# Weight products of an encoder's mixing and queries: one 32-bit matmul or three 16-bit ones

## The chip, the cores and the metric

The kernel runs on one core of a Trainium2 chip. A core has TensorE (PE, matmuls; PEld is its weight load), VectorE (DVE), ScalarE (ACT), GpSimd (POOL) and SyncE (SP, which here only issues transfers), each with its own instruction stream, and 16 DMA engines. The metric is the device time of one execution in microseconds (us).

## The reference

One layer of an encoder is applied to two groups of tokens with the same weights: a long sequence of 512 tokens (A in the kernel, four tiles of 128) and a short one of 256 (B, two tiles). All arrays are 32-bit.

```python
h = rms_norm(x, norm_mix)
aq, ak, av, mq, mk, mv, mo, gates = split(h @ w_in)      # 1024 -> 7 * 512 + 16
att = diff_attention(rope(aq), rope(ak), av, lam)        # 4 heads
att = rms_norm(att, attn_gain) * (1 - lam_init)
mem = mlstm_mixer(mq, mk, mv, mo, gates + bias, conv_w, mlstm_gain)   # conv, two scans
x = x + concat(att, mem) @ w_out                         # 1024 -> 1024
xn = rms_norm(x, norm_ffn)
q = xn @ peer_wq                                         # 1024 -> 8 heads * 256
s1, s2 = q's halves @ subkeys                            # top 16 of each, then of the pairs
x = x + sum_k gelu(xn @ u[k]) * g[k] * v[k]              # 128 experts a token of 16384
x = x + (p @ ple_w_proj) * sigmoid(rms_norm(x) @ ple_w_gate)
y = rms_norm(x, norm_final)
```

The change concerns the products with `w_in`, `w_out` and `peer_wq`.

## The kernel before

Each engine has a program of its own, written out by hand, that it runs in order; semaphores tie the programs together. B goes first, then A. For each sequence the stages are: norm and transpose (`norm`, `hT`, the activations with features on partitions); gate rows; projections of the blocks mq, mk, mv, mo (`project`); six slots for B or twelve for A (`mixing_slots`), in which the blocks aq, ak, av are projected piece by piece between the matmuls of the scans; attention (`attend`); the output projection (`mix_out`, `catT` holds the transposed concatenation); norm and queries (`queries`, 16 groups h, each followed by its scores). Then the experts' up loop (L999, L1011) and down loop (L1044) run over all tokens, and a tail adds the last gate.

The weights come in 13 blocks of 1024 rows by 512 columns for each sequence: seven of `w_in`, two of `w_out`, four of `peer_wq` (`PER_SEQ` = 13). SP loads each block as 2 MB of 32-bit numbers (`load_block`, L524) into one of two buffers of `W` once PE has read the block before the last. In the blocks mq and mk, and in the queries, the weights are the stationary operand and the activations stream (256 columns for B, 512 for A); in the others the activations are stationary and 512 weight columns stream. A product over 1024 features is eight matmuls (`contract`, L740; the slots' pieces are L844 and L854). The 32-bit matmuls are recorded as two each.

While A is being mixed, DVE has background work: the search of B's best experts and the dot products of B's tokens with rows that POOL gathers from `peer_u` (L1709). `plan_mixing` deals it out in numbers to the slots ("slot"), attention ("att"), the output projection ("cat", "out") and the queries ("wq"); DVE's program calls `fill` at these points. The gathers go through POOL's queue.

The up and down loops already work on pairs of bf16 numbers whose sum stands for a 32-bit one, with three matmuls for each product. For that, A's normalised activations are split by one instruction on ACT (L1246) and one on DVE (L1620) during A's queries, and those of B in the same manner elsewhere.

The lines that the steps below touch: L1093 (ACT copies transposed activations), L1214 and L1218 (ACT copies the concatenation, with the gains as scales), L1464 and L1466 (DVE convolution), L1511 (DVE: weights of the scan from PE's L808), L1519 (DVE: the scan's results from PE's L819), L1551 (DVE: maxima of attention scores), L1598 (DVE adds the output projection to x), L1681 (DVE, search), L1161 and L1163 (ACT copies of a slot's product).

## Time and profile before

| | |
|---|---|
| time, median of 3 runs | 2391.12 us (2390.58 to 2400.83) |
| span of the profiled execution | 2395.4 us (the page gives no other time of it) |
| busy: PE, DVE, ACT, POOL | 94%, 75%, 33%, 32% |
| B: to its first slot, slots, attention, output, queries | 88.5, 58.1, 28.4, 35.4, 62.9 us |
| A: gates and projections, slots, attention, output, queries | 128.1, 139.6, 52.6, 78.9, 130.5 us |
| up and down loops, then the tail | 1449.0, then 143.4 us |

The stages were cut at the instructions that begin them, so each ends where the next begins on PE. Busy time of different engines overlaps; where an engine is not the one that the others wait for, its idle time is free.

### The profile page before, as it was taken

The page shows a single profiled execution, that of the slowest core. Times are in us where ns is not written, and L with a number is a line of the kernel's source. Part 1 is how long each engine was busy: PE and PEld are TensorE (multiplying, and loading weights), DVE is VectorE, ACT ScalarE, POOL GpSimd, SP SyncE. Part 2 cuts the span into 40 slices and gives each one's busy share as a digit, 9 for nine tenths or more (in the row PEclk, how much of TensorE's full clock was granted, in tenths as well). Part 3 has the DMA queues.
Part 4 walks back from the last instruction along what each step waited for, and adds up shares of the span by engine and source line. Part 5 has one row for each costly group of instructions (what it writes and reads, how often), then busy time and mean ns, then how long its engine had stood idle before and what let it go on. Part 6 is the DMA issues. An engine that isn't in the chain of part 4 may idle for free.

```text
span 2395.4 us, 27328 instructions
## 1 busy us (share of the span) xinstructions
PE 2252.4 (94%) x9992; PEld 1122.7 (47%) x9992; DVE 1795.5 (75%) x3557; ACT 789.7 (33%) x1223; POOL 768.1 (32%) x617
## 2 busy tenths in 40 slices
PE   7989999987989889999999999869999999999897
PEld 5446644545445435445455454324444444444443
DVE  3350088778846689999999987678988898888373
ACT  4241112117121224454454444323223333233203
POOL 0000101110737203323233344444444445444150
PEclk9989999999999999999999999989999999999998
DMA  5323413213869647878888899999999999999271
GB/s 175 140 81 133 147 71 123 80 62 123 296 247 371 240 154 261 310 277 297 290 300 295 288 364 352 376 388 389 389 389 388 389 388 387 388 384 332 92 237 53
DMA packets 244053, 625.41 MB, mean 261 GB/s; under 512 B 18640, under 2 KB 84560, under 8 KB 232656
## 3 DMA queue, kind: packets, MB, share of 16 engines
q1 hardware_dynamic: 146544, 275.49, 32.6%
q0 software_dynamic: 75776, 274.76, 31.3%
q10 hardware_dynamic: 21600, 73.41, 7.7%
q8 instruction: 80, 1.31, 0.2%
q14 instruction: 53, 0.43, 0.1%
HBM read 547.05 MB, written 76.55 MB: 260 GB/s over the span
## 4 chain that ended last, share of the span: by engine, by line
PE 58%; DVE 30%; DMA 6%; issue 2%; ACT 1%; POOL 1%; SPq 1%; DVEq 0%; ACTq 0%
PE ps L1044 28%; PE ps L740 21%; DVE arena L1709 6%; DVE arena L1608 5%; DVE arena L1789 3%; PE ps L844 3%; DMA arena<-peer_u,pk 3%; DVE pk L1632 2%; DVE pk L1629 2%; DVE arena L1785 1%; DVE arena L1786 1%; PE ps L999 1%; DVE pk L1631 1%; POOL arena L677 1%; DVE arena L1630 1%
## 5 line engine op out<-in xcount | busy, mean ns | idle before, releaser
L999 PE MATMUL ps<-arena 128*128 128x512 bf16 x3072 | 681.9, 381 | 24.7 <-DVE arena L1608 17.6
L1044 PE MATMUL ps<-arena 128*128 128x512 bf16 x3072 | 665.9, 380 | 19.3 <-DVE arena L1815 19.3
L677 POOL DMA_INDIRECT arena<-peer_u,pk x256 | 363.3, 1419 | 642.5 <-DVE pk L1709 578.5
L740 PE MATMUL ps<-arena 128*128 128x512 f32 (+2 forms) x1552 | 551.0, 512 | 6.0 <-DMA arena<-peer_wq 2.3
L677 POOL DMA_INDIRECT arena<-peer_v,pk x256 | 357.3, 1396 | 430.5 <-DVE arena L1724 400.5
L1044 PEld LDWEIGHTS ps<-arena 128*128 128x128 bf16 x3072 | 301.2, 98 | 384.1 <-issue 23.4
L999 PEld LDWEIGHTS ps<-arena 128*128 128x128 bf16 x3072 | 298.3, 98 | 379.8 <-DVE arena L1608 23.3
L740 PEld LDWEIGHTS ps<-arena 128*128 128x128 f32 x1552 | 284.2, 192 | 250.5 <-issue 238.0
L1709 DVE CUSTOM_DVE_ANT_0 arena<-arena 128x1024 f32<-128x1024 f32 x256 | 309.3, 1220 | 114.5 <-DMA arena<-peer_u,pk 113.0
L1724 DVE SCALAR_TENSOR_TENSOR arena<-arena,pk 128x1024 f32<-128x1024 f32 x256 | 328.1, 1282 | 79.4 <-DMA arena<-peer_v,pk 72.4
L1365 ACT ACTIVATE arena<-arena 128x1024 bf16<-128x1024 f32 x128 | 134.6, 1054 | 447.6 <-PE ps L1044 234.6
L1327 ACT ACTIVATE arena<-ps 128x512 f32<-128x512 f32 x128 | 76.4, 597 | 309.8 <-PE ps L999 279.5
L1608 DVE TENSOR_TENSOR arena<-arena 128x1024 bf16<-128x1024 f32 x128 | 156.1, 1220 | 17.6 <-ACT arena L1258 17.4
L1820 DVE TENSOR_TENSOR arena<-arena 128x1024 bf16<-128x1024 f32 x128 | 155.7, 1218 | 0.0
L1258 ACT ACTIVATE arena<-arena 128x1024 bf16<-128x1024 f32 x128 | 135.5, 1060 | 53.4 <-ACT arena L1327 24.7
L1338 ACT ACTIVATE arena<-ps 128x512 f32<-128x512 f32 x128 | 126.2, 1090 | 30.7 <-PE ps L1011 27.8
L660 POOL TENSOR_SCALAR_AFFINE_SELECT arena<-arena 128x128 f32<-128x128 f32 x48 | 18.0, 392 | 322.1 <-ACT arena L1140 321.6
L844 PE MATMUL ps<-arena 128*128 128x512 f32 x216 | 103.0, 598 | 1.5 <-issue 1.5
L1815 DVE TENSOR_TENSOR arena<-arena 128x512 bf16<-128x512 f32 x128 | 87.7, 686 | 19.7 <-ACT arena L1370 18.5
L1810 DVE TENSOR_TENSOR arena<-arena 128x512 f32<-128x512 f32 x128 | 87.4, 684 | 0.0
L1789 DVE TENSOR_TENSOR arena<-arena,pk 128x1024 bf16<-128x1024 bf16 x128 | 82.3, 684 | 0.0
L1370 ACT ACTIVATE arena<-arena 128x512 bf16<-128x512 f32 x128 | 78.3, 613 | 7.2 <-DVE arena L1810 7.2
(180 smaller groups left out, 1601.9 us busy)
## 6 DMA issues: line engine op xcount, KB each, us to landing
arena<-uT SPq DMA_DIRECT2D x128, 512.0 KB, 5.4
arena<-peer_v SPq DMA_DIRECT2D x64, 1024.0 KB, 16.7
scr_gelu<-arena ACTq DMA_DIRECT2D x128, 256.0 KB, 5.2
scr_gates<-arena ACTq DMA_DIRECT2D x16, 2048.0 KB, 11.5
arena<-scr_gelu SPq DMA_DIRECT2D x64, 512.0 KB, 12.6
arena<-scr_gates SPq DMA_DIRECT2D x32, 1024.0 KB, 17.7
arena<-w_in SPq DMA_DIRECT2D x14, 2048.0 KB, 7.9
arena<-peer_wq SPq DMA_DIRECT2D x8, 2048.0 KB, 11.3
```

Of the source, the lines that this page charges most:

```text
L677: g.indirect_dma_start(out=u_rows[place], out_offset=None, in_=peer_u if r < NS * NSLOT else peer_v, in_offset=bass.IndirectOffsetOnAxis(a ...
L740: mm = nc.tensor.matmul(out, lhs(c), rhs(c), start=(c == 0), stop=(c == n - 1))
L844: nc.tensor.matmul(ps[:, 6 + grp % 2, :], hT[s][:, c, t * P:(t + 1) * P], W[:, n % 2, c, :], start=(c == 0), stop=False)
L999: mm = nc.tensor.matmul(ps[:, n % 2, :], w[n % 4][:, c, :], x[:, c, :], start=(c == 0 and w is uh and x is xh), stop=(c == DC - 1 and w is ...
L1044: mm = nc.tensor.matmul(ps[:, 2 * t + half, :], abf[b][:, pa, k, t * P:(t + 1) * P], vbf[b][:, pv, k, half * 512:half * 512 + 512], start= ...
L1258: a.activation(uh[n % 4], uf[:, n % 4].rearrange("p (c n) -> p c n", c=DC), ACT.Copy).then_inc(uh_done, 1)
L1365: a.activation(vbf[b][:, 0, k], vf[b][:, k], ACT.Copy).then_inc(vh_done, 1)
L1608: v.tensor_tensor(ul[n % 4], x, uh[n % 4], ALU.subtract).then_inc(u_split, 1)
L1709: v.tensor_tensor_reduce(x, x, xn[:, i], 1.0, 0.0, ALU.mult, ALU.add, dots[:, i, k:k + 1]).then_inc(row_used, 1)
L1724: v.scalar_tensor_tensor(x, u_rows[place], coef[:, i, k:k + 1], x, ALU.mult, ALU.add).then_inc(row_used, 1)
L1789: v.tensor_tensor(units[:, 2 + part], units[:, 1], over_keys(gT[:, part]), ALU.mult).then_inc(oh_ready, 1)
L1820: v.tensor_tensor(vbf[b][:, 1, k], vf[b][:, k], vbf[b][:, 0, k], ALU.subtract).then_inc(vl_done, 1)
```

## The change

The 32-bit operands of the products with `w_in`, `w_out` and `peer_wq` (and with the gate weights) become pairs: hi, the number rounded to bf16, and lo, the rest rounded to bf16. `contract3` makes each product of three bf16 matmuls, hi with hi, hi with lo, lo with hi.

For B each weight block is loaded in two halves of 1 MB into three raw buffers (`load_raw`). ACT casts a half to hi (`cast_w`), DVE subtracts to get lo (`split_w`), both into `Ws`, which lies where `W` lay; SP then stores the 2 MB of halves to DRAM (`store_block`, `scr_w`). A loads its 13 blocks from `scr_w` already split. Where casts and splits stand in ACT's and DVE's programs is written out by hand. The gains of attention and mixer, formerly scales of the copies into `catT`, are folded into the split of `w_out`. Activations: ACT writes hi where it copied before (`norm_halves`; the copies into `catT`), DVE subtracts lo from the same place in PSUM (`low_parts`, `low_cat`). A's halves for the up loop are the same ones, so L1246 and L1620 go. The dots dealt to "cat" are spread over "cat" 0, 1 and 2; some semaphores become common to both sequences; POOL's `pads("A")` now waits for the last split of B and comes after `scores_out("B")`.

```diff
         at["att", m] = []
-    at["cat", 0] = take(dots, 6) + [("scale", 1, 0)] + take(dots, 6)
+    at["cat", 0] = take(dots, 4) + [("scale", 1, 0)]
     for g in range(2 * TILES["A"]):
+        if 1 <= g < TILES["A"]:
+            at["cat", g] = take(dots, 4 if g < 3 else 0)
         at["out", g] = take(dots, (4, 4, 4, 4, 4, 4, 2, 0)[g])
     for q in range(2 * PH):
...
         def _(sp):
+            def load_raw(n, part):
+                b = 2 * n + part
+                if b >= 3:
+                    sp.wait_ge(w_split, b - 2)
+                sp.dma_start(raw[b % 3], w_source(n).rearrange("(c p) n -> p c n", p=P)[:, 4 * part:4 * part + 4],
+                             ).then_inc(raw_ready[b % 3], 16)
+
+            def store_block(n):
+                sp.wait_ge(w_split, 2 * (n + 1))
+                sp.dma_start(scr_w[n], W[:, n % 2].rearrange("p c n -> p (c n)")).then_inc(w_stored[n % 2], 16)
+
             def load_block(n):
-                if n >= 2:
-                    sp.wait_ge(*block_read(n - 2))
-                sp.dma_start(W[:, n % 2], w_source(n).rearrange("(c p) n -> p c n", p=P)).then_inc(w_ready[n % 2], 16)
+                sp.wait_ge(*block_read(n - 2))
+                src = scr_w[n - PER_SEQ].rearrange("p (c n) -> p c n", c=DC) if n < 2 * PER_SEQ else \
+                    w_source(n).rearrange("(c p) n -> p c n", p=P)
+                sp.dma_start(W[:, n % 2], src).then_inc(w_ready[n % 2], 16)
...
-            def wait_block(n):
-                pe.wait_ge(w_ready[n % 2], 16 * (n // 2 + 1))
+            PASSES = ((0, 0), (0, 1), (1, 0))
+
+            def wait_block(n, c=0):
+
+                if n >= PER_SEQ:
+                    if c == 0:
+                        pe.wait_ge(w_ready[n % 2], 16 * ((n - PER_SEQ) // 2 + 1))
+                elif c % 4 == 0:
+                    pe.wait_ge(w_split, 2 * n + c // 4 + 1)
+
+            def contract3(out, lhs, rhs, block=None, lo=0, hi=DC):
+                for c in range(lo, hi):
+                    if block is not None:
+                        wait_block(block, c)
+                    for a, b in PASSES:
+                        mm = nc.tensor.matmul(out, lhs(a, c), rhs(b, c), start=(c == 0 and a + b == 0),
+                                              stop=(c == DC - 1 and a == 1))
...
                     n = w_index(s, i)
-                    if t == 0:
-                        wait_block(n)
+                    block = n if t == 0 else None
                     if slot >= 2:
                         pe.wait_ge(q["proj_copied"], grp - 1)
+
+                    def piece(lo, hi):
+                        return contract3(ps[:, 6 + grp % 2, :], lambda a, c: hT[s][:, a, c, t * P:(t + 1) * P],
+                                         lambda b, c: Ws[n % 2][:, b, c, :], block, lo, hi)
+
                     done = 0
                     for e, (kind, h, j) in enumerate(between):
                         share = DC * (e + 1) // (len(between) + 1)
-                        for c in range(done, share):
-                            nc.tensor.matmul(ps[:, 6 + grp % 2, :], hT[s][:, c, t * P:(t + 1) * P], W[:, n % 2, c, :],
-                                             start=(c == 0), stop=False)
+                        if share > done:
+                            piece(done, share)
                         done = share
                         if kind == "bc":
                             broadcast(h)
...
+                    a.activation(into[:, 0, 4 * half:4 * half + 4, t * P:(t + 1) * P],
+                                 ps[:, half, :].rearrange("p (c n) -> p c n", c=4), ACT.Copy).then_inc(N["hi"], 1)
+
+            def cast_w(n):
+
+                if n >= 2:
+                    act.wait_ge(*block_read(n - 2))
+                    act.wait_ge(w_stored[n % 2], 16 * (n // 2))
+                out_proj = NIN <= n < NIN + 2
+                if n == NIN:
+                    act.wait_ge(consts_ready, 16 * 4)
+                    act.wait_ge(lam_done, 1)
+                for part in range(2):
+                    b = 2 * n + part
+                    act.wait_ge(raw_ready[b % 3], 16 * (b // 3 + 1))
+                    if out_proj:
+                        for c in range(4):
+                            ins = a.activation(Ws[n % 2][:, 0, 4 * part + c], raw[b % 3][:, c], ACT.Copy,
+                                               scale=again08 if part == 0 else mgain[:, c:c + 1])
+                    else:
+                        ins = a.activation(Ws[n % 2][:, 0, 4 * part:4 * part + 4], raw[b % 3], ACT.Copy)
...
                         qk_copy(slot - 1)
+                    if s == "B" and slot % 2 == 1:
+                        cast_w(6 + slot // 2)
                     fill("slot", slot)
...
+                        act.wait_ge(q["ctrans"], ONCE["ctrans"] * (s == "A") + 2 * t + k + 1)
+                        a.activation(catT[s][:, 0, H * k:H * k + H, t * P:(t + 1) * P],
+                                     ps[:, 6 * (t % 2) + k, :].rearrange("p (c n) -> p c n", c=4), ACT.Copy).then_inc(q["cat_hi"], 1)
+                if s == "B":
...
-                norm_copies(k, nt, hT[s])
+                norm_halves(k, nt, hF[s])
+                if s == "B":
+                    cast_w(NIN + 3)
                 for h in range(2 * PH):
...
-                        a.activation(xh, hT[s], ACT.Copy).then_inc(x_split, 1)
+                    if s == "B" and h in (3, 7):
+                        cast_w(NIN + 4 + h // 4)
                     if h == 2 * PH - 2 and s == "A":
...
-            norm_copies("mixB", 2, hT["B"])
+            act.wait_ge(gw_ready, 32)
+            a.activation(gw[:, 0].rearrange("p c k n -> p (c k n)"), gw_raw, ACT.Copy).then_inc(gw_split, 1)
+            norm_halves("mixB", 2, hT["B"])
+            cast_w(0)
+            cast_w(1)
             norm("mixA", range(4), junk, 16)
             grp = take_projection("B", 0, 0)
-            norm_copies("mixA", 4, hT["A"])
+            norm_halves("mixA", 4, hT["A"])
+            cast_w(2)
             forget("B")
             act.wait_ge(lam_part, 2)
             a.activation(lexp, lsum, ACT.Exp).then_inc(lam_part, 1)
             for i in range(1, 3):
                 grp = take_projection("B", i, grp)
+                cast_w(i + 2)
             columns("B")
             grp = take_projection("B", 3, grp)
...
 
+            def low_parts(k, i):
+                into = {"mixB": hT["B"], "mixA": hT["A"], "ffnB": hF["B"], "ffnA": hF["A"]}[k]
+                for half in range(2):
+                    dve.wait_ge(N["hi"], norms_before(k, "hi") + 2 * i + half + 1)
+                    at = (slice(None), slice(4 * half, 4 * half + 4), slice(i * P, (i + 1) * P))
+                    v.tensor_tensor(into[:, 1][at], ps[:, half, :].rearrange("p (c n) -> p c n", c=4), into[:, 0][at],
+                                    ALU.subtract).then_inc(N["hT"], 1)
+
+            def split_w(n):
+
+                for part in range(2):
+                    b = 2 * n + part
+                    dve.wait_ge(w_hi, b + 1)
+                    if NIN <= n < NIN + 2:
+                        for c in range(4):
+                            ins = v.scalar_tensor_tensor(Ws[n % 2][:, 1, 4 * part + c], raw[b % 3][:, c],
+                                                         again08 if part == 0 else mgain[:, c:c + 1],
+                                                         Ws[n % 2][:, 0, 4 * part + c], ALU.mult, ALU.subtract)
+                    else:
+                        ins = v.tensor_tensor(Ws[n % 2][:, 1, 4 * part:4 * part + 4], raw[b % 3],
+                                              Ws[n % 2][:, 0, 4 * part:4 * part + 4], ALU.subtract)
+                    ins.then_inc(w_split, 1)
...
                             mlstm_out(h, j)
+                    if s == "B" and slot % 2 == 1:
+                        split_w(6 + slot // 2)
                     fill("slot", slot)
...
+
+                def low_cat(t):
+                    for k in range(2):
+                        dve.wait_ge(q["cat_hi"], ONCE["cat_hi"] * (s == "A") + 2 * t + k + 1)
+                        at = (slice(None), slice(H * k, H * k + H), slice(t * P, (t + 1) * P))
+                        v.tensor_tensor(catT[s][:, 1][at], ps[:, 6 * (t % 2) + k, :].rearrange("p (c n) -> p c n", c=4),
+                                        catT[s][:, 0][at], ALU.subtract).then_inc(q["cat_done"], 1)
+
+                low_cat(0)
+                low_cat(1)
                 fill("cat", 0)
                 for g in range(2 * nt):
                     i, t = divmod(g, nt)
+                    if 1 <= g and g + 1 < nt:
+                        low_cat(g + 1)
+                        fill("cat", g)
+                    if g == nt and s == "B":
+                        split_w(NIN + 2)
                     dve.wait_ge(q["out_done"], g + 1)
...
+                    if i >= 2:
+                        low_parts(k, i - 2)
+                for i in range(nt - 2, nt):
+                    low_parts(k, i)
+                if s == "B":
+                    for n in range(NIN + 3, PER_SEQ):
+                        split_w(n)
...
             norm("mixB", range(4, 6), wbc, 1, hn)
+            dve.wait_ge(gw_split, 1)
+            v.tensor_tensor(gw[:, 1].rearrange("p c k n -> p (c k n)"), gw_raw, gw[:, 0].rearrange("p c k n -> p (c k n)"),
+                            ALU.subtract).then_inc(gw_split, 1)
+            for i in range(2):
+                low_parts("mixB", i)
+            split_w(0)
             gate_rows("B")
+            split_w(1)
             norm("mixA", range(4), wbc, 1, hn)
+            split_w(2)
...
             for c in range(H):
                 convolve("B", c)
+            split_w(3)
             scans("B")
             dve.wait_ge(lam_part, 3)
             v.tensor_scalar(nlam, lexp[:, 1:2], lexp[:, 0:1], LAM_INIT, ALU.subtract, ALU.subtract).then_inc(lam_done, 1)
             for c in range(H, 2 * H):
                 convolve("B", c)
+            split_w(4)
+            split_w(5)
             mixing_slots("B", nothing)
             attend("B", nothing)
             mix_out("B", nothing)
```

Instructions move on three engines. The first place is DVE's program for B between the last part of the convolution and the weighted maxima of the first scan slot (L1511 before, L1635 after; `arena` is the SBUF array, `ps` PSUM, `small` a table of scalars). Before:

```order
L1464 TENSOR_SCALAR arena<-arena,small 128x256
L1466 SCALAR_TENSOR_TENSOR arena<-arena,small 128x256 x4
L1511 SCALAR_TENSOR_TENSOR arena<-ps,arena 128x256
L1511 SCALAR_TENSOR_TENSOR arena<-ps,arena 128x128 x2
L1511 SCALAR_TENSOR_TENSOR arena<-ps,arena 128x256
L1497 TENSOR_TENSOR arena<-arena,small 128x64
L1498 TENSOR_TENSOR arena<-arena,small 128x64
L1499 TENSOR_TENSOR arena<-arena,small 128x64
```

With the change:

```order
L1588 TENSOR_SCALAR arena<-arena,small 128x256
L1590 SCALAR_TENSOR_TENSOR arena<-arena,small 128x256 x4
L1553 TENSOR_TENSOR arena<-arena 128x2048 x4
L1635 SCALAR_TENSOR_TENSOR arena<-ps,arena 128x256
L1635 SCALAR_TENSOR_TENSOR arena<-ps,arena 128x128 x2
L1635 SCALAR_TENSOR_TENSOR arena<-ps,arena 128x256
L1621 TENSOR_TENSOR arena<-arena,small 128x64
L1622 TENSOR_TENSOR arena<-arena,small 128x64
L1623 TENSOR_TENSOR arena<-arena,small 128x64
```

Four subtractions of 128x2048 (blocks 4 and 5) now stand between the convolution and the maxima.

The second place is ACT's program for B from the last slots to the first exponentials of attention (L1179 before, L1270 after; L1163 and L1252 copy a slot's product). Before:

```order
L1163 ACTIVATE arena<-ps 128x512
L1145 ACTIVATE arena<-ps 128x4x128
L1140 ACTIVATE arena<-ps,small 128x256
L1140 ACTIVATE arena<-ps,small 128x128 x2
L1140 ACTIVATE arena<-ps,small 128x256
L1163 ACTIVATE arena<-ps 128x512
L1179 ACTIVATE arena,small<-ps,small 128x256 x4
```

With the change:

```order
L1234 ACTIVATE arena<-ps 128x4x128
L1172 ACTIVATE arena<-arena,small 128x512 x8
L1252 ACTIVATE arena<-ps 128x512
L1234 ACTIVATE arena<-ps 128x4x128
L1229 ACTIVATE arena<-ps,small 128x256
L1229 ACTIVATE arena<-ps,small 128x128 x2
L1229 ACTIVATE arena<-ps,small 128x256
L1252 ACTIVATE arena<-ps 128x512
L1172 ACTIVATE arena<-arena,small 128x512 x8
L1270 ACTIVATE arena,small<-ps,small 128x256 x4
```

Two groups of eight scaled casts (blocks 7 and 8) have come in, the second right before the exponentials.

The third place is SP's queue from B's output projection to the first loads for A, which held only loads. Before:

```order
L524 DMA arena<-w_out 128x8x512 x2
L557 DMA arena<-norm_ffn 128x1024
L560 DMA arena<-subkeysT 128x2048
L524 DMA arena<-peer_wq 128x8x512 x4
L524 DMA arena<-w_in 128x8x512 x7
```

With the change:

```order
L536 DMA arena<-w_out 128x4x512
L536 DMA arena<-peer_wq 128x4x512
L541 DMA scr_w<-arena 128x4096
L536 DMA arena<-peer_wq 128x4x512 x2
L541 DMA scr_w<-arena 128x4096
L598 DMA arena<-norm_ffn 128x1024
L601 DMA arena<-subkeysT 128x2048
L536 DMA arena<-peer_wq 128x4x512 x2
L541 DMA scr_w<-arena 128x4096
```

The loads of half-blocks (128x4x512) now alternate with the stores of whole split blocks (128x4096).

## Rows read from the trace of the kernel before

**Rows 1.** The page, busy time by engine, its share of the span, instructions.

```profile
PE 2252.4 (94%) x9992; PEld 1122.7 (47%) x9992; DVE 1795.5 (75%) x3557; ACT 789.7 (33%) x1223; POOL 768.1 (32%) x617
```

**Rows 2.** Windows: stretch, its length, busy us of each engine, granted PE clock, DMA share, GB/s.

```profile
0.00:88.50 88.50, 73.42 (x277) 47.49 (x277) 32.59 (x74) 33.85 (x64) 4.51 (x22) 1.00 0.47 166
88.50:146.60 58.10, 57.23 (x192) 30.09 (x193) 23.21 (x104) 11.92 (x27) 4.46 (x16) 1.00 0.30 109
146.60:175.00 28.40, 18.69 (x97) 13.49 (x98) 18.07 (x56) 18.78 (x73) 0.22 (x3) 0.76 0.21 75
...
210.40:273.30 62.90, 62.84 (x320) 55.94 (x320) 0.00 (x0) 11.90 (x31) 10.37 (x14) 1.00 0.38 130
273.30:401.40 128.10, 126.44 (x301) 53.26 (x300) 98.75 (x338) 23.95 (x36) 1.45 (x2) 1.00 0.24 87
401.40:541.00 139.60, 128.36 (x429) 64.48 (x428) 100.10 (x377) 24.76 (x53) 26.26 (x46) 0.99 0.26 89
...
593.60:672.50 78.90, 67.98 (x192) 35.01 (x192) 64.08 (x113) 18.25 (x44) 44.75 (x34) 0.91 0.81 285
672.50:803.00 130.50, 127.88 (x392) 64.48 (x393) 70.73 (x107) 24.51 (x35) 80.19 (x69) 0.99 0.82 300
```

**Rows 3.** The chain of waits: start, duration, what, records in the piece.

```profile
45.90 27.55 PE ps L740 x96
...
225.85 3.46 PE ps L740 x16
...
273.39 13.87 PE ps L740 x32
...
658.24 14.16 DMA arena<-peer_wq
...
688.20 0.89 PE ps L947 x8
689.09 6.87 PE ps L740 x16
...
1514.46 10.37 PE ps L999 x48
```

**Rows 4.** PE's instruction groups by shape: records, busy us, mean ns, idle before.

```profile
L1011 PE MATMUL ps<-arena 128*128 128x128 bf16 x1024 | 69.2, 218 | 8.9 <-DVE arena L1789 8.9
```

**Rows 5.** The same view for ACT and DVE, over the whole span.

```profile
L1246 ACT ACTIVATE arena<-arena 128x4096 bf16<-128x4096 f32 x1 | 3.6, 3609 | 0.0
...
L1466 DVE SCALAR_TENSOR_TENSOR arena<-arena,small 128x512 f32<-128x512 f32 x32 | 24.1, 752 | 1.1
...
L1598 DVE TENSOR_TENSOR arena<-ps,arena 128x512 f32<-128x512 f32 x12 | 8.3, 688 | 28.1 <-PE ps L740 28.1
...
L1620 DVE TENSOR_TENSOR arena<-arena 128x4096 bf16<-128x4096 f32 x1 | 4.4, 4420 | 0.0
```

**Rows 6.** The chain of waits, around B's first maximum, then in A's slots.

```profile
147.43 0.70 DVE small L1551
...
510.32 1.14 PE ps L808 x2
...
520.51 2.08 PE ps L808 x2
```

**Rows 7.** DVE's waits, 290 to 401.4 us, then 401.4 to 541: releaser, us, times, longest.

```profile
DVE arena L1464 <- ACT arena L1104: 10.4, 2, 7.3
...
DVE arena L1511 <- PE ps L808: 16.1, 9, 5.0
DVE small L1519 <- PE ps L819: 14.3, 12, 2.4
```

**Rows 8.** DVE's waits, 593 to 803 us.

```profile
DVE arena L1709 <- DMA arena<-peer_u,pk: 70.0, 45, 25.0
```

**Rows 9.** Windows in A's queries, as in rows 2.

```profile
710.00:720.00 10.00, 10.00 (x37) 5.43 (x36) 6.19 (x9) 1.79 (x3) 8.78 (x6) 1.00 1.04 413
720.00:730.00 10.00, 10.00 (x32) 4.98 (x31) 7.45 (x12) 1.79 (x3) 8.18 (x8) 1.00 0.93 332
```

More of the change, by code:

```diff
@@ L194 @@
 EARLY = dots_at(MIX_PLAN, [("slot", i) for i in range(3 * TILES["A"])])
-LATER = [("cat", 0)] + [("out", g) for g in range(2 * TILES["A"])]
+LATER = [("cat", t) for t in range(TILES["A"])] + [("out", g) for g in range(2 * TILES["A"])]
 WIDE = EARLY + dots_at(MIX_PLAN, LATER + [("wq", q) for q in range(12)])
@@ L852, in mixing_slots @@
                             weighted_sums(h, j)
-                    for c in range(done, DC):
-                        mm = nc.tensor.matmul(ps[:, 6 + grp % 2, :], hT[s][:, c, t * P:(t + 1) * P], W[:, n % 2, c, :],
-                                              start=(c == 0), stop=(c == DC - 1))
-                    mm.then_inc(q["proj_done"], 1)
+                    piece(done, DC).then_inc(q["proj_done"], 1)
                     if 1 <= slot <= 2 * nt:
@@ L1445, in norm @@
                         scaled(k, tiles, i - 1, gain, loads, into)
+                    if i >= 2 and k == "mixA":
+                        low_parts(k, i - 2)
+                if k == "mixA":
+                    low_parts(k, len(tiles) - 1)
             def gate_rows(s):
```

169 lines of the change are left out of this document (99 added, 70 removed).

## The prediction

> **What bounds the kernel now.** I read the page's busy shares first: PE is busy for 94% of the span, DVE for 75% [rows 1]. An average over stages with different limits does not say what a cheaper matmul is worth, so next came the windows, one for each stage of the program [rows 2]. Up to 803 us they show three kinds of stage: PE full and DVE nearly idle (the short sequence's queries, 210 to 273 us: PE 62.84 of 62.90, DVE 0.00); PE full and DVE nearly as full (the long sequence's projections, 273 to 401 us: DVE 98.75 of 128.10); PE full beside DMA queues near their top (the long queries, 672 to 803 us: DMA share 0.82, 300 GB/s). From 803 us on come the expert loops, which the change leaves as they are but for the small splitting of activations; the tail keeps its 32-bit matmuls. So what is won or lost before 803 us passes through to the end. Third came the instruction groups by shape, then the chain of waits for what one matmul really takes, then the waits of DVE and PE.
>
> **The price of a product.** In the chain eight 32-bit matmuls of 512 columns, recorded as sixteen, take 6.87 us, 859 ns each; eight of 256 columns take 3.46 us, 432 ns each; 48 bf16 matmuls of 512 columns take 10.37 us, 216 ns each [rows 3]. Three bf16 passes at 512 columns are 648 ns, 211 ns less. At 256 columns no bf16 row exists. From above it is 216 ns (a price as for 512 columns), from below the 68 ns that a 128-column bf16 matmul with a weight load of its own takes (1024 in 69.2 us [rows 4]). I take half of 216, 108 ns, since 32-bit goes from 859 to 432 with the columns; three passes are 324 ns, 108 ns less. Affected are 528 products of 512 columns (112 for the short sequence B, 416 for the long sequence A), 192 of 256 columns (all in B) and the gates (16 in each). PE's saving is 528 x 0.211 = 111.6, 192 x 0.108 = 20.7 and about 5 for the gates: 137 us, of which B has 46 and A has 91.
>
> **Sequence B: it pays for the splitting.** Each of 13 weight blocks gets two casts of 128x2048 on ACT and two subtractions of 128x2048 on DVE. The trace has both forms at 4096 elements: 3609 ns (L1246) and 4420 ns (L1620) [rows 5]; half and a little fixed cost give 1.9 and 2.28 us, so 50 us of ACT and 59 us of DVE. Both engines have the room in B by their sums (DVE 32.59 of 88.5 us, then 23.21 of 58.1 [rows 2]); what counts is where the splits stand in the order.
> - *To the first slot (0 to 88.5 us).* PE saves 4 x 3.5 us on the blocks and about 2 on the gates. Against it, splits 0 to 5 (27 us of DVE) and twelve low parts at the 688 ns of L1598 (8 us) go into a DVE that was idle 56 us, but splits 4 and 5 stand between the last convolution and the first slot's maxima. Worked along the order, the second block's products start at 46.6 us (45.9 before) [rows 3] and the first slot where it did, near 88.5. I count 0.
> - *Six slots (88.5 to 146.6 us).* PE saves 8 x 0.211 = 1.7 us a slot, 10.3 in all. Splits 6 and 7 (after slots 1 and 3) keep DVE for 4.6 us each, behind casts, while PE waits for the weighted maxima: 6 to 7 us a time, so the last slot ends some 3 to 5 us later. Block 8 is scaled: eight ACT casts of 512 (an eighth of 3609 ns and a fixed cost, 0.6 us) and eight DVE instructions (752 ns, L1466) [rows 5], about 8 us one behind the other, and it stands before the first attention maximum, which now starts at 147.43 us, 0.8 us behind the slots [rows 2, 6]. I take +12.6 us at that maximum. What is queued behind it is the whole attention.
> - *Output projection.* Four groups of 8 x 0.211 give -6.8; low parts and the split of block 9 return about 1.3. -5.5.
> - *Queries (210 to 273 us).* The row has PE full and DVE idle, so the three splits are covered: 16 x 8 x 0.108 = -13.8, less 0.5 for a late first block: -13.3.
> Sum for B: 0 + 12.6 - 5.5 - 13.3 = -6.2 us. Bounds: all splits hidden -46; none hidden, +34 (rival 2).
>
> SP's queue gets new work in B: 13 stores of 2 MB between half-block loads. The rows show B's DMA share at 0.21 to 0.48 [rows 2], so I price them at nothing; a load that waits for a store is covered by PE's 10.4 us per block. The Trainium skill (DMA: Bandwidth & Descriptors, "Queues, rings and completion order") says that descriptors of one issuer's ring are consumed in ring order, so a raw half-block would stand behind a 2 MB store; no run here shows a store on SP's queue. By that rule 3 MB at the 300 GB/s of the long queries would be 10 us, just PE's block, and the sum would stay or lose a few us per slot.
>
> **Sequence A: it only gains, but PE is not alone.** The weights come already split, with the same bytes, so A adds 16 low parts on DVE, and loses a 128x4096 cast and subtraction [rows 5].
> - *Gates and projections (273 to 401 us).* DVE has 98.75 us of work here, and from 290 us on it waits only 10.4 us, for the first convolution inputs [rows 2, 7]; after that it runs without a break to the slots. So only what PE wins before DVE starts arrives: 3.5 on the gates and 2 x 1.7 on the first groups, 7 us of some 30 (gates 13.87 us for 16 products, 0.867 each, 10.4 after [rows 3]). The rest becomes a PE wait before the slots.
> - *Twelve slots (401 to 541 us).* PE can win 12 x 1.7 = 20. DVE works 100.1 of 139.6 us and waits 30.4 us for PE in two places [rows 2, 7], so most of it can arrive: slot 0's matmuls fall into the wait just described (5.9), eight slots give 1.2 each, the last three, where the chain of waits goes through DVE's search of scores, 2 in all: 17.5.
> - *Attention:* untouched, 0.
> - *Output projection (594 to 672 us).* PE can win 13.5. But DVE, busy 64.08 of 78.9 us with 38 dots, now also makes the low parts of the concatenation (8 at 0.69 us, 5.5) and of the normalised tiles (8 more, 5.5), and in order: a third tile's product waits for its low part behind eight dots, and a tile's transposes for the low part of the tile before. PE's last group may end 8 us earlier, and the 14.16 us load that follows it [rows 3] with it, yet DVE's last addition does not, and the norm behind it grows by some 3 us to about where the load used to end. I take 1; bounds -8 (DVE's new work all in line, less its waits for rows) and 13.5.
> - *Queries (672 to 803 us).* A group is 6.87 us of product and 0.89 of scores before [rows 3] and 5.18 + 0.89 after: 27 us if PE bounds. But DVE's dots wait 70.0 us for gathered rows from 593 to 803 us [rows 8], and in two windows from 710 us on the DMA share is 1.04 and 0.93, at 413 and 332 GB/s [rows 9]. Twelve groups have four gathers each, issued on POOL's queue ahead of the next scores, so a late gather holds back ACT's copy and PE. Four rows of 512 KB, 256 KB of scores and a share of the weight loads are 2.9 MB a group, 370 GB/s over 7.76 us; at the 413 of the better window that is 7.0 us. 12 x 0.76 and, with fewer gathers (2, 2, 2, 0), 4 x 1.69 make 16; bounds 0 and 27.
> Sum for A: 7 + 17.5 + 1 + 16 = 41.5, less 9 for what the following paragraph prices: 32.5 us.
>
> **New waits and the clock.** In A six or seven PE waits appear or grow (before slot 0, in slots, before the queries). After a wait for DVE, the same pair of matmuls (L808) takes 2.08 us instead of 1.14 [rows 6], 0.94 more; with half as much for those behind it, 1.4 us at half clock; the granted clock falls to 0.76 in B's attention, where PE is busy 18.69 of 28.4 us [rows 2]. Six or seven times 1.4 us is the 9 us. The Trainium skill (TensorE: Matmul & The Clock Gate, Part 1) says that the throttled clock is the default and activity releases it; the row agrees. By that rule a PE that idles in many short places would run at 1.2 GHz between them, too.
>
> **The forecast.** 6.2 + 32.5 = 39 us of the profiled span of 2395.4 us. That span is 4.3 us over the median of the runs, 2391.1 (the page gives no other time of the profiled execution); against the median it makes 2352 us.
>
> **Rivals.**
> 1. *All of PE's saving arrives*: 137 us, 2254 us. For it: PE 94% busy. Against it: DVE's unbroken run in A. 0.04.
> 2. *Splits are exposed in B* (slower). Where each block's cast, subtraction, and wait are in line, a block costs 1.9 x 2 + 2.28 = 6.1 us, 13 of them 80 us against PE's 46: B loses 34; if A also gives only 13, the time is 2412 us. It decides from the point where the exposed part passes 46 us plus A's gain. For it: in-order engines and splits 6 to 8 before maxima. Against it: B's queries with DVE at 0.00. 0.08.
> 3. *A is bound by DVE and gathers*: slots and queries give almost nothing, A 8 and B 6: 2377 us. For it: DVE 98.75 us and DMA share 1.0. Against it: DVE's 30.4 us of waiting for PE. 0.13.
> 4. *The change does not do what it says*: a bf16 pass of 256 columns takes what one of 512 takes, 216 ns. Three are 648 ns (432 before), 192 products lose 41 us where 21 were to be won: 62 us off, 2414 us. For it: no such row exists. Against it: the 68 ns at 128 columns, weight load included [rows 4]. 0.02.
>
> **How the numbers follow.** The forecast has 0.73, with a range of its own of 2330 to 2374 (B +-10, A +-12, together +-22 where they err alike). To hold 8 in 10 the range takes in rival 3 and a little on the other side: 2325 to 2384. No change is within 0.5%, 12 us, which is about what a measurement of this kernel can tell. Faster: 0.73 + most of rival 3 + 0.04 = 0.85; same: 0.06; slower: rivals 2 and 4, 0.09.
>
> **What would show it.** In the profile after: three passes of 8 products in 5.2 us (512 columns) and 2.6 us (256 columns); the first attention maximum of B near 160 us, B's queries from 217 to 267 us; a PE wait of about 20 us for DVE before A's slots, with DVE as full as before; A's queries at 7.0 us a group or less, with DVE waiting for gathers; expert loops as long as before. I am wrong if B's queries start after 230 us, if A's projections shorten by 20 us or more, or if the up loop stretches because of dots that were pushed into it.

## The result, and the profile after

The changed kernel takes 2378.0 us (median of 7 runs, 2377.2 to 2384.4), the kernel before 2392.3 beside it: a ratio of 0.9946 (0.9930 to 0.9963), 13 us faster. Forecast were 2352 us, 39 us faster: the sign was right, the time is in the range, and the size is a third of what was forecast. Rival 3 gave nearly this time (2377), but with other terms. The profiled execution has a span of 2376.3 us, 19.1 less than before, so the stages below add up to 19.

The page after the change, busy time by engine, answers to [rows 1]:

```profile
PE 2146.3 (90%) x10744; PEld 1078.4 (45%) x10744; DVE 1875.5 (79%) x3631; ACT 831.2 (35%) x1243; POOL 768.9 (32%) x617
```

PE has 106 us less to do, and the span is 19 us shorter. DVE has 80 us more. Where the other 87 us went is read stage by stage, from the windows at the changed kernel's own borders (start to end, length, busy us of PE, PEld, DVE, ACT, POOL, granted clock, DMA share, GB/s); they answer to [rows 2]:

```profile
84.90:155.40 70.50, 55.08 (x240) 29.93 (x240) 37.66 (x116) 24.44 (x40) 6.78 (x16) 0.85 0.63 234
155.40:190.40 35.00, 19.25 (x97) 13.57 (x98) 24.96 (x67) 22.68 (x78) 0.00 (x0) 0.71 0.35 121
...
220.60:273.30 52.70, 51.44 (x448) 45.69 (x448) 13.48 (x6) 21.13 (x37) 10.33 (x14) 0.96 0.69 254
273.30:369.20 95.90, 94.35 (x441) 42.63 (x441) 74.98 (x252) 22.30 (x35) 1.69 (x6) 1.00 0.31 113
369.20:393.00 23.80, 6.92 (x24) 2.65 (x24) 22.53 (x81) 3.20 (x6) 4.07 (x7) 0.75 0.43 155
393.00:528.80 135.80, 111.44 (x506) 59.05 (x506) 101.80 (x385) 23.51 (x49) 24.04 (x39) 0.92 0.20 67
...
588.30:667.70 79.40, 55.89 (x240) 27.71 (x240) 65.14 (x114) 11.80 (x24) 45.48 (x34) 0.80 0.81 298
667.70:790.00 122.30, 101.47 (x514) 54.46 (x515) 68.53 (x110) 20.29 (x34) 76.69 (x72) 0.90 0.85 318
```

Ahead of the expert loops PE is no longer full anywhere but in B's queries and A's projections. The table sets the same steps beside the forecast; a step runs from one mark to the next, and the marks were read from PE's rows of both traces.

| step | forecast, us | measured, us | from - to, before | after |
|---|---|---|---|---|
| B to the start of its output projection | +12.6 | +15.4 | 0 - 175.0 | 0 - 190.4 |
| B's output projection and norm | -5.5 | -5.2 | - 210.4 | - 220.6 |
| B's queries | -13.3 | -10.3 | - 273.4 | - 273.3 |
| A to its attention | -24.5 | -12.8 | - 541.7 | - 528.8 |
| A's attention | 0 | +0.9 | - 600.3 | - 588.3 |
| A's output projection and norm | -1 | +7.2 | - 672.5 | - 667.7 |
| A's queries to the last store of scores | -16 | -12.2 | - 803.1 | - 786.1 |
| half clock after waits in A | +9 | (in the steps) | | |
| loops and tail | 0 | -2.1 | - 2395.4 | - 2376.3 |

### The profile page after: what moved, and what is told of

Its sections match the earlier page's. It is cut to its first block, busy times and chain, and to the rows that moved or that the text cites. A ratio compares the mean times of both kernels' runs of the same rounds, so it can differ in the third digit from the quotient of the medians.

```text
span 2376.3 us, 28963 instructions
## 1 busy us (share of the span) xinstructions
PE 2146.3 (90%) x10744; PEld 1078.4 (45%) x10744; DVE 1875.5 (79%) x3631; ACT 831.2 (35%) x1243; POOL 768.9 (32%) x617
## 4 chain that ended last, share of the span: by engine, by line
PE 42%; DVE 37%; DMA 9%; POOL 4%; issue 3%; ACT 2%; SPq 1%; DVEq 0%; ACTq 0%; POOLq 0%
PE ps L1106 28%; PE ps L809 6%; DVE arena L1854 6%; DMA arena<-peer_u,pk 5%; DVE arena L1749 5%; POOL arena L727 4%; DVE arena L1945 3%; PE ps L791 2%; DVE pk L1777 2%; DVE pk L1774 2%; DVE pk L1776 2%; PE ps L1062 2%; DVE arena L1775 2%; DVE arena L1590 2%; DVE arena L1941 1%
## 5 line engine op out<-in xcount | busy, mean ns | idle before, releaser
L727 POOL DMA_INDIRECT arena<-peer_u,pk x256 | 356.1, 1391 | 651.5 <-DVE pk L1854 586.0
L1106 PEld LDWEIGHTS ps<-arena 128*128 128x128 bf16 x3072 | 301.1, 98 | 384.5 <-issue 23.8
L1062 PEld LDWEIGHTS ps<-arena 128*128 128x128 bf16 x3072 | 298.8, 98 | 379.7 <-DVE arena L1749 28.2
L809 PE MATMUL ps<-arena 128*128 128x512 bf16 (+1 forms) x2160 | 441.8, 361 | 15.3 <-DVE arena L1722 8.7
L809 PEld LDWEIGHTS ps<-arena 128*128 128x128 bf16 x2160 | 215.4, 100 | 219.9 <-issue 38.1
L791 PE MATMUL ps<-arena 128*128 128x512 f32 (+1 forms) x400 | 128.6, 476 | 1.4 <-ACT arena L1182 1.4
L1971 DVE TENSOR_TENSOR arena<-arena 128x512 bf16<-128x512 f32 x128 | 87.7, 686 | 14.5 <-ACT arena L1467 13.7
L791 PEld LDWEIGHTS ps<-arena 128*128 128x128 f32 x400 | 67.0, 196 | 60.3 <-issue 57.9
```

Source lines behind the costliest of these rows:

```text
L727: g.indirect_dma_start(out=u_rows[place], out_offset=None, in_=peer_u if r < NS * NSLOT else peer_v, in_offset=bass.IndirectOffsetOnAxis(a ...
L791: mm = nc.tensor.matmul(out, lhs(c), rhs(c), start=(c == 0), stop=(c == n - 1))
L809: mm = nc.tensor.matmul(out, lhs(a, c), rhs(b, c), start=(c == 0 and a + b == 0), stop=(c == DC - 1 and a == 1))
L1062: mm = nc.tensor.matmul(ps[:, n % 2, :], w[n % 4][:, c, :], x[:, c, :], start=(c == 0 and w is uh and x is xh), stop=(c == DC - 1 and w is ...
L1106: mm = nc.tensor.matmul(ps[:, 2 * t + half, :], abf[b][:, pa, k, t * P:(t + 1) * P], vbf[b][:, pv, k, half * 512:half * 512 + 512], start= ...
```

## The experiments

Ratios are to the kernel before on the same chip, with 95% intervals; the changed kernel itself has 0.9946. Three give PE back its work, then one thing at a time is moved, then the moves are put together.

### Three passes made four, in B

```diff
-                    for a, b in PASSES:
+                    for a, b in PASSES + (((1, 1),) if more else ()):
...
-                        ... lambda b, c: Wn[:, b, c, :], block)
+                        ... lambda b, c: Wn[:, b, c, :], block, more=s == "B")
```

(the same `more` in slots, output and queries; the gates keep three passes)

> B's projections, slots, output and queries get a fourth pass (lo with lo), so a product of 512 columns takes 4 x 216 = 864 ns, what the 32-bit one took (859); the splits stay. What it is slower by against the changed kernel (2378 us) is what three passes win in B. Theory (the splits' place in the order of DVE and ACT took what PE won): queries 10, output 5, the way to the slots 0 to 4, slots 3 to 8: 18 to 27 us slower, 2396 to 2405. Rival (PE still sets the end everywhere in B and something else, such as the stores, costs the time): nearly all of PE's 44 us, 2415 or more.

Measured: 2409.8 us, ratio 1.0082 (1.0059 to 1.0104), 32 us slower than the changed kernel by the ratios. That lies between the 18 to 27 expected and the rival's 37 or more, and with the intervals it decides little; the trace says more. PE's rows of the changed kernel, then of this one, where A's gate product begins (start, us, matmul):

```profile
273.33 10.54 PE L809 MATMUL ps<-arena,gw 128*36 128x512 bf16 x48
```

```profile
302.90 7.30 PE L809 MATMUL ps<-arena,gw 128*36 128x512 bf16 x33
```

In the profiled execution (span 2397.1 us, the fast end of its runs) B ends 29.6 us later, and 8.8 of these are given back further on. So three passes win 30 us in B, and the splits with all that belongs to them (casts, low parts, stores, the waits and half clock they bring) take 30 us back, since B of the changed kernel ends where it did before. No run leaves out the stores alone, so their share isn't separated.

### Three passes made four, in A

(the same edit with `s == "A"`)

> The same for A: projections, slots, output and queries with a fourth pass, 88 us more of PE work. Theory (DVE's order in the slots and in the output, gathers in the queries set A's end): 5 on the first groups, 6 in the slots, 0 to 5 in the output, 10 to 15 in the queries: 20 to 30 us slower, 2398 to 2408 (the splits' cost in B stays). Rival (PE sets the end and its half clock after waits ate the gain): 50 us or more, 2428 and up.

Measured: 2403.0 us, ratio 1.0048 (1.0030 to 1.0065), 24 us slower, as the theory had it: of the 88 us of PE work that were put back, 24 arrive as time. The rival is out.

### Four passes in A's slots alone

(the same edit in the slots' pieces)

> Only A's twelve slots get the fourth pass, 20.7 us more of PE work, as in the kernel before. Theory (DVE's program bounds the slots): 0 to 6 us slower, with PE's waits for DVE shorter by about as much as the passes. Rival 1 (PE bounds them): 20 us slower. Rival 2 (half clock after PE's new waits): the granted clock in the slots goes back from 0.92 to 0.99 and the time is the same or 2 to 5 us better.

Measured: 2385.4 us, ratio 0.9987 (0.9968 to 1.0006), about 10 us over the changed kernel by the ratios and 7 by the spans, a little over the 0 to 6 expected. In the slots themselves it is 1 us: the first scores of A's attention (PE) stand at 528.77 us in the changed kernel and, with 20.7 us more of PE work ahead of them, here:

```profile
529.80 1.99 PE L936 MATMUL ps<-arena 64*128 64x512 f32 x8 [0.89 <-ACT arena L1252]
```

PE's waits in the slots (engine, line, waited for: us, times, longest), first of the changed kernel, then of this one, are what paid:

```profile
PE ps L875 <- DVE arena L1635: 34.8, 8, 19.0
PE ps L886 <- DVE small L1650: 5.3, 7, 4.0
```

```profile
PE ps L875 <- DVE arena L1635: 25.4, 8, 17.7
PE ps L886 <- DVE small L1650: 2.7, 1, 2.7
```

PE still waits 28 us for DVE. The windows of the slots, first of the changed kernel, then of this one:

```profile
393.00:528.80 135.80, 111.44 (x506) 59.05 (x506) 101.80 (x385) 23.51 (x49) 24.04 (x39) 0.92 0.20 67
393.00:529.80 136.80, 122.61 (x583) 65.78 (x595) 101.88 (x385) 23.43 (x49) 22.96 (x39) 0.97 0.20 67
```

The 20.7 us are an estimate at 216 ns a matmul; PE's busy time grew by 11 us only, because the granted clock is 0.97, not 0.92. So rival 1 is out, but rival 2 isn't yet: if half clock were the cost, the slots would have kept their length here as well. The next run parts the two. The other 6 us come after the slots, in parts that the edit doesn't touch (A's queries start 4.2 us later, the up loop 1.5); why is open. The kernel with the scores on ACT's queue, below, starts its queries 3.7 us later with nothing changed ahead of them, so less than some 4 us at one mark of one profiled execution says little.

### The slots' dots moved behind the norm

```diff
-        at["slot", i] = take(search, 2) + take(dots, 1)
+        at["slot", i] = take(search, 2)
...
+    at["norm", 0] = take(dots, 12)
...
+                if s == "A":
+                    fill("norm", 0)
                 for h in range(2 * PH):
                     fill("wq", h)
```

> The twelve dot products that stand one to a slot in A's slots move behind the norm before A's queries, where DVE waits for rows: 12 x 1.3 = 15.7 us less of DVE work in the slots. Theory (DVE bounds the slots): the slots shorter by 10 to 16 us, the time 2362 to 2370. Rival (PE at half clock, or the round trips between PE and DVE, bound them): slots shorter by 0 to 4, 2374 to 2380.

Measured: 2373.0 us, ratio 0.9921 (0.9903 to 0.9938), 6 us faster (4.6 by the spans), less than was expected, and the interval overlaps that of the changed kernel. The slots did what the theory said, PE's first scores of A's attention, then the window of the slots:

```profile
514.73 1.99 PE L937 MATMUL ps<-arena 64*128 64x512 f32 x8 [0.89 <-ACT arena L1253]
```

```profile
393.00:514.70 121.70, 105.06 (x495) 56.65 (x504) 87.31 (x358) 23.43 (x49) 10.72 (x30) 0.97 0.10 35
```

14.0 us earlier, for 14.5 us of DVE's busy time taken out (15.7 estimated); the rival had 4 at most. With the rows above: 20.7 us of PE work put in moved the slots by 1 us, 14.5 us of DVE work taken out moved them by 14, and in all three kernels their length is DVE's busy time and 34 to 35 us more. DVE's program bounds them, and rival 2 is out too. But 8 of the 14 us are gone by the start of A's queries and more after; that the gathers, which now come later, take them is likely but not shown.

### The output projection's dots moved behind the norm, after and before the change

```diff
-            at["cat", g] = take(dots, 4 if g < 3 else 0)
-        at["out", g] = take(dots, (4, 4, 4, 4, 4, 4, 2, 0)[g])
+            at["cat", g] = take(dots, 2 if g < 3 else 0)
+        at["out", g] = take(dots, (2, 2, 3, 3, 3, 2, 0, 0)[g])
+    at["norm", 0] = take(dots, 15)
```

(and `fill("norm", 0)` as above; in the kernel before, "cat" 0 goes from twelve dots to eight, and 15 move as well)

> Of the 38 dot products in A's output projection 15 move behind the low parts of the norm, into the wait of DVE for rows at the start of A's queries: 15 x 1.3 = 19.6 us less of DVE's work before the queries. Theory (DVE's order bounds the output projection after the change; it costs 7 us against the kernel before): the queries start 10 to 15 us earlier and most of it stays, 2363 to 2370 us. Rival (the rows' transfers bound this stretch): what is won before the queries is lost in them, 2375 to 2380.

> The same 15 dot products moved in the kernel before the change, as a control. Theory (there PE's 32-bit products and the load behind them bound the output projection, DVE does not): the start of the queries moves by 0 to 3 us, 2386 to 2391. Rival (DVE bounded it there too): 8 to 15 us faster, as in the changed kernel.

Measured: 2362.7 us, ratio 0.9881 (0.9861 to 0.9901) with the change, and 2390.5 us, ratio 0.9999 (0.9986 to 1.0012) without it. Moving 15 dots is worth 15 us in the one and nothing in the other: what it lifts, the change brought. PE's waits from 590 to 675 us, of the kernel before (where the first queries wait for the load of the query weights), of the changed kernel, then of the changed kernel with the dots moved:

```profile
PE ps L734 <- ACT arena L1093: 4.3, 1, 4.3
...
PE ps L740 <- DMA arena<-peer_wq: 2.3, 1, 2.3
```

```profile
PE ps L785 <- DVE arena L1539: 9.9, 3, 7.2
PE ps L809 <- DVE arena L1722: 7.5, 1, 7.5
PE ps L785 <- DVE arena L1531: 4.6, 1, 4.6
PE ps L809 <- DVE arena L1539: 1.4, 1, 1.4
```

```profile
PE ps L786 <- DVE arena L1540: 6.3, 3, 3.5
PE ps L810 <- DVE arena L1540: 1.4, 1, 1.4
PE ps L810 <- issue: 0.2, 1, 0.2
```

L1722 and L1539 are the low parts of the concatenation and of the normalised tiles. They stood behind dots, and dots behind rows. A's queries start at 645.9 us in place of 667.7, 22 us earlier (10 to 15 were expected), and 15 (ratios) to 19 (spans) of them last.

### B's splits cut and spread

```diff
-                    if s == "B" and slot % 2 == 1:
-                        split_w(6 + slot // 2)
+                    if s == "B" and 1 <= slot <= 4:
+                        split_w(6 + (slot - 1) // 2, ((slot - 1) % 2,))
...
                 low_cat(1)
+                if s == "B":
+                    split_w(NIN + 1)
```

(`cast_w` likewise, block 8's behind the copies of the concatenation)

> In B's slots the casts and splits of blocks 6 and 7 are cut into their two parts, one after each of slots 1 to 4; block 8 moves from before the attention to the output projection, where it is needed 10 us later. Nothing is left out. Theory (the place of the splits in the order costs B what PE won): PE's waits of 6.6 and 5.2 us in the slots halve, the first attention maximum comes 8 us earlier: B ends 10 to 15 us earlier, 2363 to 2368 us. Rival (it is the amount of ACT's and DVE's work or the stores that costs): 2375 to 2381.

Measured: 2374.8 us, ratio 0.9944 (0.9923 to 0.9966): no difference. B ends 2.6 us earlier; the slots became 4 us longer. The theory of the place fell in this form. DVE's waits for ACT's casts from 84 to 190 us, of the changed kernel and of this one:

```profile
DVE arena L1549 <- ACT arena L1172: 6.6, 2, 4.2
DVE arena L1553 <- ACT arena L1175: 4.5, 3, 2.2
```

```profile
DVE arena L1550 <- ACT arena L1172: 9.3, 2, 5.2
DVE arena L1554 <- ACT arena L1175: 6.8, 4, 2.2
```

ACT casts behind its copy of the slot's product, DVE's split waits for the cast, and the next slot's weighted maxima wait behind it, in each slot now. So a second form, in which DVE's part stands one slot behind the cast, and block 8's split behind the first addition of the output projection:

```diff
-                    if s == "B" and 1 <= slot <= 4:
-                        split_w(6 + (slot - 1) // 2, ((slot - 1) % 2,))
+                    if s == "B" and 2 <= slot <= 5:
+                        split_w(6 + (slot - 2) // 2, ((slot - 2) % 2,))
```

> As the spread splits, but each DVE part stands one slot behind ACT's cast (block 6 after slots 2 and 3, block 7 after slots 4 and 5, block 8 after the first addition of the output projection), so that DVE finds the cast done. In the spread kernel DVE waited 16.1 us for casts in the slots and after them. Theory (the split costs by the wait for its cast, which ACT does behind a copy of PE's product, more than by its 2.3 us): PE's waits in B's slots fall from 14 to under 8 us, B ends 6 to 10 us earlier than in the changed kernel, 2367 to 2372 us. Rival (the amount of work in the round between DVE and PE costs, wherever its cast stands): as spread, B 2 to 3 us earlier, 2374 to 2378.

Measured: 2372.5 us, ratio 0.9919 (0.9895 to 0.9943), a gain of some 6 us (4.4 by the spans) whose interval overlaps that of the changed kernel: by the times alone it isn't shown. In the trace it is plain, PE's first scores of B's attention and A's gates, then PE's and DVE's waits:

```profile
146.32 1.14 PE L936 MATMUL ps<-arena 64*128 64x256 f32 x8 [0.89 <-ACT arena L1252]
...
262.41 2.77 PE L809 MATMUL ps<-arena,gw 128*36 128x512 bf16 x12
```

```profile
PE ps L875 <- DVE arena L1636: 8.0, 4, 2.5
...
DVE arena L1554 <- ACT arena L1175: 3.1, 3, 1.9
```

The scores come at 146.3 us where the changed kernel has 155.4, A starts 10.9 us earlier, with the same splits. Of the 10.9 us 6.6 are lost again by the start of A's queries, most of them in the output projection, where DVE's dots still stand.

### Scores stored from ACT's queue, and everything together

```diff
+                    if s == "A":
+                        act.wait_ge(q["ps_copied"], h + 1)
+                        act.dma_start(scr_s[0:4, :, h].rearrange("t p n -> p t n"), sst[s][:, h % 2]).then_inc(...)
...
                 pool.wait_ge(Q[s]["ps_copied"], q + 1)
-                pool.dma_start(scr_s[0:4, :, q].rearrange("t p n -> p t n"), sst[s][:, q % 2],
-                               ).then_inc(score_out[s][q % 2], 16)
```

> In A's queries the scores are stored from ACT's queue and not from POOL's, where they stand behind the gathers. Theory (a late store holds back ACT's copy and PE's scores; PE waits 12.3 us for it): 5 to 12 us faster, 2366 to 2373. Rival (DMA bandwidth bounds, whatever the queue): 2375 to 2380, and the last gathers come later instead.

Measured: 2370.7 us, ratio 0.9906 (0.9887 to 0.9925), 9.5 us faster by the ratios, 5.6 by the spans. ACT's waits for the stores fall from 45.8 us (8 times) to 32.7 (10 times) in the queries. But PE's long wait, 11.2 us before the last groups' scores, stays (10.8): there ACT, in order, waits for DVE's dots before it may cast the first blocks of the up loop (3.3 us behind a late store in the one, 12.5 us in the other), and that is a wait for rows. The mechanism that I had named was half of it.

> The dots behind the norm and the scores on ACT's queue together. Theory (two costs in different places: DVE's order before the queries, 14 us, and the stores' queue in them, about 7): 2353 to 2360 us. Rival (one bound, the rows' transfers, behind both): as the dots alone, 2361 to 2366.

> These two and the splits behind their casts. If B's end is passed on whole, 6 to 10 us under the kernel with the two alone: 2345 to 2353 us. If the gathers in A's queries bound the rest, 2353 to 2360.

> Control: the dots behind the norm and the scores on ACT's queue, both in the kernel before the change. Theory (they lift bounds that only the change brought to the fore; before it PE's 32-bit products set the pace in both places): 2386 to 2393 us, no difference from the kernel before. Rival (they would have been gains of their own, about 26 us, with no part in the change's result): 2362 to 2370.

| kernel | us | ratio | interval |
|---|---|---|---|
| change, dots behind norm, ACT's queue | 2351.7 | 0.9833 | 0.9812 to 0.9855 |
| the same, and splits behind casts | 2339.3 | 0.9780 | 0.9758 to 0.9801 |
| before, dots behind norm, ACT's queue | 2386.3 | 0.9972 | 0.9958 to 0.9986 |

All three together are the fastest here: 2339.3 us, 53 us under the kernel before and 40 under the changed one, more than the 31 of the three moves alone. Both kernels with the change are faster than was expected (2353 to 2360, and 2345 to 2353). The two moves for A are worth 27 us with the change and 6 or 7 without it; the control was expected to show none, and its interval, 0.9958 to 0.9986, doesn't hold 1. As the dots alone gave nothing in the kernel before, those 6 or 7 are likely the stores' move, which then was a gain of its own for the larger part of its 9.5; no run moves the stores alone there. With the two moves the splits behind their casts give 12 us, against 6 without. The intervals don't part these, but the traces agree: of some 11 us that B wins, 9 reach the end in the one and 4 in the other. What B wins is passed on once A doesn't wait for dots.

## Why the prediction came out too high

**Prices: right.** Three passes of eight products take 5.27 us at 512 columns (two groups in 10.55) and 2.62 us at 256 (5.2 and 2.6 said). The chain of waits of the changed kernel (start, us, what):

```profile
242.00 2.62 PE ps L809 x24
...
284.71 10.55 PE ps L809 x48
```

The splits' groups up to 300 us (busy us, mean ns, idle before and what ended it), casts and subtractions, 1.9 and 2.28 us said:

```profile
L1175 ACT ACTIVATE arena<-arena 128x2048 bf16<-128x2048 f32 x22 | 41.0, 1904 | 14.0 <-PE ps L809 9.8 <-DMA arena<-w_in 4.3
```

```profile
L1553 DVE TENSOR_TENSOR arena<-arena 128x2048 bf16<-128x2048 f32 x22 | 49.5, 2287 | 29.9 <-ACT arena L1175 29.9
```

Rival 4 is out with these rows, and rival 1 with the time. The stores on SP's queue cost nothing that a PE wait shows, as priced; ACT's casts wait 4.3 us for raw halves.

**B: -6.2 said, 0 measured.** The signs of all steps were right; the step to the attention (+12.6) was short by 3 us, the queries (-13.3) by 3. The waits themselves were priced about right. PE's waits from 84 to 190 us:

```profile
PE ps L875 <- DVE arena L1635: 8.9, 2, 6.6
PE ps L936 <- ACT arena L1270: 8.4, 1, 8.4
PE ps L886 <- DVE small L1650: 5.6, 3, 5.1
```

In the slots that is 2.3 us behind blocks 4 and 5, then 6.6 and 5.1 behind blocks 6 and 7 (6 to 7 us a time said; block 7 is scaled too, which the sum overlooked), and in the attention 8.4 us behind block 8 (about 8 said). The term that the sum put at nothing without a reason is the half clock behind these waits: its 9 us were for A alone. PE's rows around the 6.6 us wait:

```profile
104.32 1.46 PE L809 MATMUL ps<-arena 128*128 128x512 bf16 x6
112.36 1.22 PE L875 MATMUL ps<-arena 128*128 128x256 f32 x2 [6.58 <-DVE arena L1635]
...
116.79 2.74 PE L809 MATMUL ps<-arena 128*128 128x512 bf16 x6
```

The same six matmuls take 2.74 us in place of 1.46. In B's slots the granted clock is 0.85 (1.00 before), and PE is busy for 55.08 us, where 57.23 less the 10.3 saved would be 46.9: 8 us, by this estimate (no run changes the clock alone). The slots are 12.4 us longer, which is 14.5 us of waits and these 8, less the 10.3; 3.6 us come back because they start earlier. In the queries the clock is 0.96, and PE is busy for 51.44 us, 2.4 more than 62.84 less 13.8.

The 29.9 us in DVE's row are its waits for casts, but most of them were free: DVE's row for B's output projection and queries, 190 to 275 us, has

```profile
DVE arena L1553 <- ACT arena L1175: 23.1, 4, 13.0
```

and DVE has little else to do there. What counts are the 11.1 us (6.6 and 4.5) of the slots and the attention, shown with the spread splits. The spread splits made more of these and won nothing; the splits a slot behind their casts won 10.9 us in B, with PE's waits in the slots down to 8.7 us and the clock up to 0.92. Rival 2 had the mechanism and not the size: the splits take 30 us of PE's gain by the fourth pass in B, where it had 80 against 46.

**A's slots: the step that failed.** "DVE waits 30.4 us for PE, so most of it can arrive" [rows 7] gave 17.5 us of a possible 20; measured are 6 us. It is the largest miss of the sum. The first 7 us arrived as said: DVE's second convolution starts at 295.91 us, before at 302.82, and PE then waits 19.0 us for DVE (about 20 said). But DVE's waits from there to the attention hardly fell:

```profile
DVE small L1643 <- PE ps L886: 14.5, 12, 3.0
DVE arena L1635 <- PE ps L875: 12.8, 8, 2.2
```

14.3 and 16.1 us before, 14.5 and 12.8 after. They were not waits for the projection's pieces. With PE's work put back (four passes in the slots) they are 15.0 and 10.7 us, no longer either:

```profile
DVE small L1643 <- PE ps L886: 15.0, 12, 2.0
DVE arena L1635 <- PE ps L875: 10.7, 8, 2.2
```

That they are the way through PE and back of the scan's own products, which stay 32-bit, is read off the order of the program (PE itself had just waited for DVE) and not tested alone. That DVE sets the length is shown by the pair of experiments: 20.7 us of PE work put in, 1 us; 14.5 us of DVE work taken out, 14 us. The nine us that I set aside for half clock were real as waits (clock 0.92 against 0.99 [rows 2]) but with DVE as the bound they moved little; in B, where they weren't counted, they did.

**A's output projection: -1 said, +7.2 measured**, near the end of -8 that the bounds held open. Bound and mechanism were there (the low parts in DVE's order behind dots); I took them to be covered by the load of the query weights, and they aren't: that load no longer appears among PE's waits, DVE's low parts do. The moved dots, with the control, show it. This is the second term that failed.

**A's queries: -16 said, -12.2 measured**, the size a little off. The mechanism (a late gather holds back ACT's copy and PE) is in the traces in part: ACT waits 45.8 us for the stores behind the gathers, and the last long wait is for DVE's dots.

So rival 3, A bound by DVE and rows, was the nearest, and it had 0.13. It was right on the slots; that its time came out is partly luck, since it had A win 8 us and B 6, and A won 17 (12 of them in the queries, which it had at almost nothing), B nothing and the rest 2. What spoke for it was in the rows: from 290 us on DVE waits only 10.4 us up to the slots [rows 7], and PE's 94% doesn't say that DVE has room.

## What to carry to other kernels

When two engines are both nearly full and one of them is made faster, ask of the other's waits whether they wait for the work that gets faster or for a round trip through it; only the first kind shrinks. An instruction added to an in-order engine costs its own time and the wait for what it reads, and what it reads may stand behind someone's copy: place it one step behind its producer. A wait that it causes on PE can cost half clock behind it as well (in B's slots some 8 us behind 14.5 us of waits). After such a change look for work that was free beside the old bound (here dot products in DVE's order) and move it; the same move was worth nothing before the change and 15 us after.

## What the runs showed of the hardware

A bf16 matmul of 256 columns, which the trace before didn't have, costs 109 ns (24 in 2.62 us) with a weight load for each. And PE, faster without being the bound, got waits here and with them half clock: the scan's pair of matmuls takes 2.07 us behind its 19.03 us wait and 1.02 in the pair before it, and the granted clock in B's attention fell from 0.76 [rows 2] to 0.71, in A's output projection from 0.94 to 0.80, where the window of the kernel before, cut at the same mark as the one after, is

```profile
600.30:672.50 72.20, 64.30 (x176) 31.34 (x175) 58.62 (x103) 14.27 (x35) 44.75 (x34) 0.94 0.88 311
```

PE's rows of the changed kernel, with the idle time before and what ended it:

```profile
373.82 1.02 PE L875 MATMUL ps<-arena 128*128 128x512 f32 x2
...
395.17 2.07 PE L875 MATMUL ps<-arena 128*128 128x512 f32 x2 [19.03 <-DVE arena L1635]
```
